# LayerNorm statistics and key copies moved to VectorE, and other transfer costs in the scheduler's model

**Profiler page.** The page is one execution under the profiler, slowest core; times in us unless marked ns, Lnnn a source line. Parts: engine busy times, 40 slices in busy tenths (PEclk is TensorE's granted clock), DMA queues, the critical chain, the costliest instruction groups (busy, mean ns, idle before and its releaser), DMA issues.

```text
span 1122.5 us, 20148 instructions; the slowest of 8 cores (1112.2 to 1122.5 us)
## 1 busy us (share of the span) xinstructions
PE 1044.7 (93%) x5658; PEld 495.9 (44%) x5658; DVE 655.8 (58%) x1054; ACT 587.7 (52%) x1147; POOL 447.2 (40%) x648
## 2 busy tenths in 40 slices
PE   5968998798899899999999999999999999999993
PEld 1433463343444344554444444555444444444441
DVE  2537646573355564553788888999898333333332
ACT  3678777786433332231567766888766222222221
POOL 1043432645333634332453353655533333333332
PEclk9979999999899899999999999999999999999997
DMA  9924154159956677872892123850566456553311
GB/s 192 182 91 145 60 175 136 72 120 199 189 197 226 152 236 157 179 254 42 206 190 77 42 73 76 148 127 20 143 196 178 133 150 175 132 169 99 99 57 47
DMA packets 84012, 155.51 MB, mean 139 GB/s; under 512 B 41536, under 2 KB 48448, under 8 KB 80576
## 3 DMA queue, kind: packets, MB, share of 16 engines
q1 hardware_dynamic: 74832, 118.51, 33.8%
q0 software_dynamic: 9072, 35.72, 19.9%
HBM read 129.91 MB, written 51.10 MB: 161 GB/s over the span
## 4 chain that ended last, share of the span: by engine, by line
PE 74%; DMA 12%; POOL 4%; DVE 3%; issue 3%; ACT 2%; SPq 0%; POOLq 0%; DVEq 0%; ACTq 0%
PE bank L576 73%; POOL arena L533 3%; DMA arena<-xpT 3%; DMA arena<-w_in 3%; DMA arena<-st_h 2%; DMA arena<-arena 2%; DVE arena L533 2%; ACT arena L525 1%; DVE arena L548 1%; PE bank L574 1%; DMA o_hs<-arena 1%; DMA d_ob<-arena 1%; DMA arena<-c_late 1%; ACT L525 0%; SPq L499 0%
## 5 line engine op out<-in xcount | busy, mean ns | idle before, releaser
L576 PE MATMUL bank<-arena 128*128 128x512 bf16 (+2 forms) x5334 | 1030.5, 355 | 39.4 <-ACT arena L525 20.9
L576 PEld LDWEIGHTS bank<-arena 128*128 128x128 bf16 (+1 forms) x5334 | 478.9, 99 | 577.0 <-issue 84.0
L533 POOL TENSOR_TENSOR arena<-arena 128x1 f32<-128x1 f32 (+8 forms) x464 | 375.1, 816 | 401.1 <-DVE arena L548 215.3
L525 ACT ACTIVATE arena<-arena 128x512 f32<-128x512 f32 (+6 forms) x349 | 234.6, 692 | 226.2 <-POOL arena L533 63.8
L548 DVE SCALAR_TENSOR_TENSOR arena<-bank,arena 128x511 f32<-128x511 f32 (+3 forms) x502 | 316.8, 658 | 60.7 <-ACT arena L525 19.5
L525 ACT ACTIVATE arena<-bank,arena 128x512 f32<-128x512 f32 (+1 forms) x264 | 183.7, 703 | 143.8 <-PE bank L576 142.0
L525 ACT ACTIVATE arena<-bank 128x2 f32<-128x2 f32 (+5 forms) x419 | 148.5, 365 | 148.1 <-PE bank L576 112.9
L533 DVE TENSOR_TENSOR arena<-arena,bank 128x512 f32<-128x512 f32 (+1 forms) x121 | 79.1, 659 | 144.9 <-PE bank L576 106.3
L548 DVE SCALAR_TENSOR_TENSOR arena<-arena 128x512 bf16<-128x512 f32 (+5 forms) x114 | 100.7, 903 | 79.3 <-ACT arena L525 60.1
L548 DVE SCALAR_TENSOR_TENSOR arena<-arena,bank 128x512 f32<-128x512 f32 (+2 forms) x108 | 70.3, 655 | 100.8 <-ACT arena L525 73.9
L540 POOL TENSOR_SCALAR arena<-arena 128x1 f32<-128x1 f32 x68 | 20.7, 305 | 108.8 <-ACT arena L525 108.4
(11 more groups left out here) (21 smaller groups left out, 57.3 us busy)
## 6 DMA issues: line engine op xcount, KB each, us to landing
arena<-w_up POOLq DMA_DIRECT2D x22, 512.0 KB, 9.6
d_g<-arena SPq DMA_DIRECT2D x20, 512.0 KB, 3.1
arena<-d_g SPq DMA_DIRECT2D x20, 512.0 KB, 7.0
arena<-xpT SPq DMA_DIRECT2D x16, 512.0 KB, 8.2
arena<-w_in POOLq DMA_DIRECT2D x8, 1024.0 KB, 17.7
arena<-xp SPq DMA_DIRECT2D x16, 512.0 KB, 7.5
d_h<-arena SPq DMA_DIRECT2D x16, 512.0 KB, 5.5
arena<-d_h SPq DMA_DIRECT2D x16, 512.0 KB, 5.2
```

What stands on the lines that cost most here:

```text
L525: return self.g.op("act", lambda e: e.activation(out=_rv(out), in_=_rv(in_), func=func, **kw), reads, writes, dur, tset=TSET.get(func))
L533: return self.g.op(eng, lambda e: e.tensor_tensor(out=_rv(out), in0=_rv(a), in1=_rv(b), op=op), reads, writes, dur)
L576: r = e.matmul(_rv(out), l, rh, start=st, stop=sp)
```

**Old kernel.**

| stretch, us | TensorE busy | VectorE busy | ScalarE busy | GpSimd busy | granted clock |
|---|---|---|---|---|---|
| 50 to 100 | 36.97 | 21.75 | 35.17 | 14.27 | 0.83 |
| 100 to 150 | 47.87 | 35.84 | 42.05 | 24.52 | 1.00 |
| 150 to 200 | 45.23 | 30.56 | 35.10 | 19.23 | 0.97 |
| 200 to 250 | 42.65 | 31.57 | 42.19 | 25.52 | 0.93 |
| 250 to 300 | 42.45 | 20.69 | 31.34 | 22.18 | 0.93 |
| 560 to 620 | 60.00 | 51.91 | 41.41 | 28.03 | 1.00 |
| 1040 to 1123 | 64.41 | 23.77 | 19.53 | 26.13 | 0.92 |
| whole span | 1044.7 | 655.8 | 587.7 | 447.2 | 0.976 |

**Computes.**

```python
xn = rmsnorm(x, norm_mix_w); z = xn @ w_in        # q, f, i, og, u, v, gate_a, gate_b
# branch A: gated linear recurrence, four heads with a 128x128 state each
fg = lb + (1 - lb) * sigmoid(f)
o_rec, s_new = hgrn2_recurrence(silu(q), 1 - fg, i, log(fg), s0)
o_a = rmsnorm(o_rec * sigmoid(og), hgrn_norm_w)
# branch B: gMLP with LayerNorm, mixing inside chunks of 128 positions
v = layernorm(gelu(v), ln_v_w, ln_v_b)            # mean and variance over 512 channels
o_b = gelu(u) * (tril(W_s) @ v + b_s)
h = x + (sigmoid(gate_a) * (o_a @ w_a_out) + sigmoid(gate_b) * (o_b @ w_b_out)) @ w_o
h = h + (gelu(conv_a) * conv_b) @ w_down          # ConvFFN, causal convolution of width 3
h = h + sigmoid(rmsnorm(h) @ w_ple_gate) * (p @ w_ple_proj)
y = rmsnorm(h, final_norm_w)
```

**Change tried.** LayerNorm's sums no longer come from the accumulators of the Gelu and of a Square on ScalarE, followed by six small GpSimd operations; VectorE's bn_stats and bn_aggr give mean and variance, GpSimd adds the epsilon and takes the power -0.5, and one VectorE tensor-scalar normalizes, where ScalarE's Identity did. The key copy out of PSUM goes from ScalarE to VectorE. In the scheduler's model the DMA rate goes from 305 to 330 bytes per ns, each transfer's bytes are multiplied by 1 + 600 / packet size, and the landing delay doubles to 1600 ns.

```diff
-DMA_BW = 305.0
+DMA_BW = 330.0
 DMA_START = 900.0
-DMA_LAT = 800.0
+DMA_LAT = 1600.0
...
-                o.left = float(o.dma)
+                o.left = float(o.dma) * (1.0 + 600.0 / o.pkt)
...
+    def bn(self, out, a, reads, writes):
+        dur = (_free(a) + 120) / 0.96
+        return self.g.op("dve", lambda e: e.bn_stats(out=out, in_=a), reads, writes, dur)
+
+    def bn_aggr(self, out, a, reads, writes):
+        return self.g.op("dve", lambda e: e.bn_aggr(out=out, in_=a), reads, writes, 200.0)
...
-    def gmlp_stats(st, n):
-        s1, s2 = st[:, 0:n], st[:, 4:4 + n]
-        st2 = pST.new()
-        st3 = pST.new()
-        a, b = st2[:, 0:n], st2[:, 4:4 + n]
-        rs, nm = st3[:, 0:n], st3[:, 4:4 + n]
-        E.ts(a, s1, -1.0 / 512, None, ALU.mult, None, [st], [st2], eng="pool")
-        E.tt(b, a, s1, ALU.mult, [st2, st], [st2], eng="pool")
-        E.tt(b, b, s2, ALU.add, [st2, st], [st2], eng="pool")
-        E.ts(rs, b, 1.0 / 512, EPS, ALU.mult, ALU.add, [st2], [st3], eng="pool")
-        E.tt(rs, rs, negh[:, 0:n], ALU.pow, [st3, negh], [st3], eng="pool")
-        E.tt(nm, a, rs, ALU.mult, [st2, st3], [st3], eng="pool")
-        return st3
+    def gmlp_stats(vg):
+        st = pST.new()
+        E.bn(st[:, 0:6], vg.ap, [vg], [st])
+        ms = pST.new()
+        E.bn_aggr(ms[:, 0:2], st[:, 0:6], [st], [ms])
+        E.ts(ms[:, 1:2], ms[:, 1:2], EPS, None, ALU.add, None, [ms], [ms], eng="pool")
+        E.tt(ms[:, 1:2], ms[:, 1:2], negh[:, 0:1], ALU.pow, [ms, negh], [ms], eng="pool")
+        return ms
...
-            E.act(kh.ap, p.b(0, 512), AF.Copy, [p], [kh])
+            E.cp(kh.ap, p.b(0, 512), [p], [kh], rate=1.8)
...
-            st = pST.new()
-            E.act(vg.ap, p.f(), AF.Gelu, [p], [vg, st], accum=st[:, 0:1])
+            E.act(vg.ap, p.f(), AF.Gelu, [p], [vg])
             vn = pVN.new()
-            E.act(vn.ap, vg.ap, AF.Square, [vg], [vn, st], accum=st[:, 4:5], psum=False)
-            st3 = gmlp_stats(st, 1)
-            E.act(vn.ap, vg.ap, AF.Identity, [vg, st3], [vn], scale=st3[:, 0:1], bias=st3[:, 4:5], psum=False)
+            ms = gmlp_stats(vg)
+            E.ts(vn.ap, vg.ap, ms[:, 0:1], ms[:, 1:2], ALU.subtract, ALU.mult, [vg, ms], [vn], rate=1.6)
```

More of the change, by code:

```diff
@@ L1057, in unit_1a_sample @@
         p = tm("v")
-        st = pST.new()
         vg = pVG.new()
-        E.act(vg.ap, p.f(), AF.Gelu, [p], [vg, st], accum=st[:, 0:1])
+        E.act(vg.ap, p.f(), AF.Gelu, [p], [vg])
         vn = pVN.new()
-        E.act(vn.ap, vg.ap, AF.Square, [vg], [vn, st], accum=st[:, 4:5], psum=False)
-        st3 = gmlp_stats(st, 1)
-        E.act(vg.ap, vg.ap, AF.Identity, [vg, st3], [vg], scale=st3[:, 0:1], bias=st3[:, 4:5], psum=False)
+        ms = gmlp_stats(vg)
+        E.ts(vg.ap, vg.ap, ms[:, 0:1], ms[:, 1:2], ALU.subtract, ALU.mult, [vg, ms], [vg], rate=1.6)
         E.cp(vn.ap, vg.ap, [vg], [vn], rate=2.0)
```

**Estimate beforehand.** The prediction saw the gain in TensorE's waits in the first stage, about the first 285 us: 6 us from ScalarE, 2 from clock, 4 lost to VectorE, 2 from smaller terms, net 6 us, giving 1116 us, between 1102 and 1129.

**Effect.** New time over old: 0.9858, so faster.

The changed kernel took 1109.05 us (median of four runs; before 1123.17): a ratio of 0.9858, 95% interval 0.9824 to 0.9893. About 16 us are gone. One of the four, at 1261.25 us, ran in a slower state of the chip, with a lower granted clock on half of its cores; the ratio and the interval leave it out. The slowest core is core 2 in both profiles, and its span fell from 1122.5 to 1107.0 us.

A forecast was written before the change was run, and what follows sets the result against it.

The forecast's parts named there:

- VectorE's new work: First stage: statistics pass, aggregate, tensor-scalar and copies add about 32 us to VectorE; its waits of about 21 us grow, 4 us lost.
- the clock: First stage: TensorE's granted clock, 0.93 between 200 and 250 us, comes back in part, worth 2 us.
- That the first stage binds, and that ScalarE holds TensorE up there: About the first 285 us: TensorE idles about 35 us from 50 to 300 us; ScalarE ends 30.5 us of waits.
- ScalarE's load: First stage: Square, Identity and accumulator reads of 17 tiles, 29 us, and 16 key copies, 9.5 us, go; together 39 us.
- Waits that ScalarE ends: First stage: ScalarE loses a fifth of its 187 us of work, so a fifth of 30.5 us of waits goes, 6 us.
- GpSimd's relief: First stage: GpSimd loses four small operations a tile, about 1.3 us, 22 us in all.
- Transfers planned later: First stage: transfers are waited for less; 2 us together with the shorter statistics chain and the freer GpSimd.
- two other terms: First stage: the shorter statistics chain and the freer GpSimd, put at 2 us together with transfers planned later.
- That a newly laid order could lose up to 1131 us: Recurrence and change of stages: VectorE work queued between steps and worse luck in the order give 1131 us; slower had 0.23.

**Why the prediction was right in direction and too small in size.**

The forecast was 1116 us, 6 us less than before; measured were 1109 us, 14 to 16 us less. The main cause is the relief of ScalarE in the first stage (input projections, recurrence and gating branch): the store that closes the recurrence came at 268.1 instead of 282.3 us (medians of the eight cores). With the changed kernel's operations and ScalarE filled again with about 37 us of work whose results nobody reads, it came at 283.1 us (the traces are of several chips, and such times compare to about 5 us), and the kernel took 0.9938 of the time before instead of 0.9858, although VectorE, GpSimd and the shorter LayerNorm chain were left as changed. With the moved operations and the old transfer numbers it took 0.9856, the whole gain.

Two terms of the forecast were mis-sized: 4 us were charged for VectorE's new work, which cost nothing that shows, and the clock was put at 2 us, where 3 to 6 came back. Added up, the forecast had 4 us of idle time and 2 us of clock. On the profiled core TensorE's idle time fell by 9.3 us (77.8 to 68.5 over the span) and its busy time, for the same 5658 matmuls, by 6.2 us (1044.7 to 1038.5).

- **That the first stage binds, and that ScalarE holds TensorE up there: right.** The store that closes the recurrence came 16 us earlier on the profiled core, and the kernel's end moved by the same 16 us; up to this store the idle time fell from 50.1 to 39.3 us (medians). From the store to the end it took 834.4 us before and 835.4 after.
- **ScalarE's load, forecast 39 us less: nearly right.** The LayerNorm operations and copies are down by 31.4 us (51.3 to 29.1 and 9.8 to 0.6 up to 480 us) and the accumulator reads by 6.6; two more table loads took 2.6 us back. The page's busy time shows 31 less.
- **Waits that ScalarE ends, forecast 6 us less: right in size.** They fell by 8 us in the rows that the forecast used, 30.5 to 22.4 on the profiled core, and by 5 us in the median of the cores, 27.6 to 22.6. (The forecast's 187 us of ScalarE work are 186 in the five stretches; the fifth stays a fifth.) But this sum alone does not show the cause: with the moved operations and the old transfer numbers, just as fast, these waits were 29.8 us, and with ScalarE filled again it is the waits ended by VectorE that rose, from the changed kernel's 19.2 to 27.6 us, while ScalarE's were 24.2.
- **The clock, forecast 2 us: too small.** The matmuls are the same, so the shorter busy time, 6.2 us on the profiled core and 4.3 us in the median of the cores, is an estimate of what the clock gave back; up to the store it is 3.3 us (231.8 to 228.5), at a granted clock of 0.97 instead of 0.95. The clock has two levels, 1.2 and 2.4 GHz. In the changed kernel TensorE is busy 0.00 of the 5 us from 75 to 80 us, and from 80 to 85 us the granted clock is 0.50, the lower level; where it was busy throughout, as from 560 to 860 us, it is 1.00 before and after. The Trainium skill's page "TensorE: Matmul & The Clock Gate", section "What's actually happening", says that the clock is set by how busy the array has lately been; these stretches agree. There is no fixed rate between idle time and clock, though: up to the store, with ScalarE filled again, TensorE idled a little more than before the change (51.9 against 50.1 us) and yet was granted about 0.965 instead of 0.95.
- **VectorE's new work, forecast to cost 4 us: wrong.** About 31 us came to it, as forecast, but waits that it ends fell from 21.5 to 19.7 us. With all of VectorE's work moved and ScalarE filled again, the kernel was as fast as with the transfer numbers alone (0.9938 and 0.9941): the new VectorE work, less what the shorter chain and the freer GpSimd give, cost nothing that shows. Scaling an engine's waits with its busy time failed for the engine that had room: up to the store VectorE was busy 154 of 282 us before the change, ScalarE 203. The Trainium skill's page "Perfetto Trace Analysis", section "Optimizing Scalar/DVE Operations", says that some operations can run on either engine, and that it may make sense to move some from VectorE to ScalarE if VectorE is saturated; here ScalarE was the fuller one, and the same step the other way paid.
- **GpSimd's relief, forecast 22 us: too large.** It lost 12.7 us. The mean of 0.345 us per operation mixed the power at about 0.6 us, which stayed, with operations of about 0.18 us, which went.
- **Transfers planned later, 2 us together with two other terms: undecided.** Alone on the old kernel the three numbers gave 0.9941 (0.9899 to 0.9982), about 7 us, none of it to be seen in the first stage: the store came at 283.3 us, 282.3 before. On top of the moved operations they gave nothing visible (0.9858 with, 0.9856 without). So the parts do not add up, and how much of the gain would be theirs stays open.
- **That a newly laid order could lose up to 1131 us: not borne out.** The kernel before with a neutral scheduler number changed, and TensorE's first-stage order with it, took a ratio of 1.0000 (0.9968 to 1.0032). One new order is no proof for all of them.

What also stays open is why the key copies do so much. With them back on ScalarE the ratio is 0.9890, with the LayerNorm back instead 0.9871, though the copies are 9.5 us and the LayerNorm 29. In the latter kernel ScalarE is busy 583.9 us over the span, hardly less than the 587.7 before, and still it gains more than with the transfer numbers alone (0.9941). So the runs show that the gain of the first stage goes when ScalarE is filled again, but not that it goes by ScalarE's busy time. The copies stand between the transposes and the recurrence's matmuls, so their delay may count more than their length, and on VectorE a copy is itself shorter (0.42 instead of 0.60 us); that was not tried apart.

**What to carry to other kernels.**

Price an engine's relief in the stretch where it is the fullest of the helpers, and add to TensorE's idle time the clock that comes back with it. Measure both up to an event that closes the stage, as a store does: a window that is fixed in time holds more of the next stage once the kernel is faster. Do not charge the receiving engine by its added busy time while it has room. To tell relief from a shorter chain, put the removed work back as filler whose results nobody reads, and see whether the stage's end moves back.

**What the runs showed of the hardware.**

The VectorE operation that normalizes (512 columns, f32 to bf16, SBUF to SBUF) was forecast at up to 0.58 us and took 0.948 on average, in two sorts: six of the 16 took 0.54 us, nine 1.18 to 1.26 and one 0.98. In the ten longer ones a GpSimd operation was under way when they began; in the six of 0.54 us none was, although in five of them GpSimd began one before they ended. From the changed kernel's timeline, VectorE and then GpSimd (start, duration):

```profile
259.98 1.19 DVE L542 TENSOR_SCALAR arena<-arena 128x512 bf16<-128x512 f32 x1 [0.49 <-POOL arena L533]
261.08 0.68 DVE L533 TENSOR_TENSOR arena<-arena,bank 128x512 f32<-128x512 f32 x1
261.68 0.54 DVE L542 TENSOR_SCALAR arena<-arena 128x512 bf16<-128x512 f32 x1
```

```profile
259.30 2.27 POOL L533 TENSOR_TENSOR arena<-arena 128x1 f32<-128x1 f32 x3
261.52 0.81 POOL L499 DMA_DIRECT2D arena<-w_in  x1
```

The first normalization runs beside GpSimd's small operations and takes 1.19 us; the second meets only a DMA issue there and takes 0.54. The key copies, which read PSUM, were not lengthened: all 16 took 0.41 or 0.42 us, this one in the middle of a GpSimd operation of 2.92 us.

```profile
194.70 0.41 DVE L554 COPY arena<-bank 128x512 bf16<-128x512 bf16 x1
```

```profile
192.75 2.92 POOL L533 TENSOR_TENSOR arena<-arena 128x512 f32<-128x512 f32 x1 [3.79 <-ACT arena L525]
```

The Trainium skill's page "SBUF — State Buffer", section "SBUF: two separate sides", says that VectorE's two-port operations and GpSimd's operations hold a shared pair of ports exclusively, so that the later one waits; the durations agree with that, by which of the two began first, but no run here took GpSimd away to prove it.
